# Two-layer gated mixer on 8 cores: first weights ahead of tile 1's x, u's head columns a block ahead, last roots on ScalarE

## The chip, the cores and the metric

The kernel runs on the 8 cores of one Trainium2 chip. Each core has TensorE (PE) for matmuls, VectorE (DVE), ScalarE (ACT) and GpSimd (POOL) for elementwise work, and SyncE (SP), which here only issues DMAs. POOL issues DMAs too, all that convert float32 weights to bfloat16. The metric is the device time of the slowest core in microseconds. Within a core each engine runs its own instructions in order and waits on semaphores for the others.

## What is computed

Two layers over x of shape (2, 8192, 1024). Each layer is a pre-norm, one projection to six groups of channels, two branches, an output projection and a post-norm in front of the residual:

```python
for l in range(DEPTH):
    hn = rmsnorm(x, pre_norm[l])
    proj = jnp.einsum('bsd,dc->bsc', hn, w_in[l])
    ...
    y_a = b_a * causal_depthwise_conv3(c_a * h_a, conv_w[l], conv_b[l])
    y_a = y_a * jax.nn.silu(z_a)
    y_b = multiscale_pool(u_b, w_pool[l], pool_scale[l]) * jax.nn.silu(z_b)
    y = jnp.concatenate([y_a, y_b], axis=-1)
    out = jnp.einsum('bsc,cd->bsd', y, w_out[l])
    x = x + rmsnorm(out, post_norm[l])
return x
```

`rmsnorm` multiplies by `rsqrt(mean(x*x) + 1e-6)` and a gain. The convolution looks back 2 tokens; `multiscale_pool` subtracts u from its trailing mean over 2, 4, 8 or 16 tokens and applies a 128 x 128 map to each of four groups of channels.

## The kernel before

**Tiling.** Each core takes 2048 tokens of one batch row and 32 tokens of halo before them, since the second layer's inputs look back too. The 2080 tokens are cut into five tiles of 416, 384, 384, 512 and 384 tokens (`WIDTHS`); each tile into parts of 128 tokens (tile 0 has a part of 32, the halo, ahead of three full ones). Layer 0 runs over all tiles, then layer 1. Tokens lie on the free axis, channels on the partitions.

**Stages.** `plan_stages` writes one list of stages, and every engine walks this same list and runs what it has to do for each. A stage is (kind, l, j or part, i), with layer l, channel block j of four, tile i. For a part: PQ (ScalarE, squares with their sum), PR (POOL, mean and root by `pow`), XT (VectorE, scaled x in bfloat16), then either TR (TensorE transposes and ScalarE copies to `xs`; tiles 0 and 1 of layer 0, `by_pe`) or a DMA transpose. For a block (l, j, i): BU projects u, AC and AH project c and h, AT is the convolution, BZ and AZ project the gates (`sz`, SiLU on ScalarE), BP is the map of the pooling, AB projects b and closes the block with the product `y` on POOL (L846). UH is the head of u, 16 columns ahead of the tile: a memset (L835) for tile 0, a copy of the tile before (L838) for others; it is POOL's alone. The additions of the pooling (L714, VectorE) need `u` (copied by ScalarE, L628) and this head. BP (L559) waits for `pb`, which VectorE makes from them; for tile 0 it is closed by `corr` (L730) and L735, which read `par_sb`. For the output of a part: OM (L578), two groups of eight matmuls to 512 columns, with squares on ScalarE (L646) and `og` on VectorE (L754); OR (L811, L814), the root on POOL; OX (L764), the residual.

**Order.** `group(stage)` appends a stage, counts the due times in `due` down by one and appends what has come due. In layer 0 the blocks of tiles 0 and 1 alternate: (0, j, 0), (0, j, 1). At the start the parts of tile 0 are normed and transposed, between them WM fills TensorE with small matmuls; then BU of block (0, 0, 0), then the transposes of tile 1 (dues 1 to 3), then AC.

**Loads.** LX is a load of a tile's x on SP's queue; the one of tile 1 also issues `par` (L461) behind its x. LQ loads one of six groups of block 0's weights (L781, POOL), LW the weights of another block in two DMAs (L788, L791), LO half of the output weights (L795), LG a gain. LX of tile 2 waits for the larger half of block 1's weights:

```python
if kind == "LX":
    if i == 2:
        e.wait_ge(d_wa[1], 16)
    ...
    if i == 1:
        e.dma_start(out=par_sb[:], in_=par[:, :]).then_inc(d_par, 16)
```

There are eight PSUM banks, one per group in turn; a group waits until the one eight before it has been read.

Of the kernel before, what the change touches and what calls it, by code (L numbers as in the profile page):

```python
# [8 lines left out]
ALU = mybir.AluOpType  # L9
# [63 lines left out]

def halves_of(l, p, i):

    return 2 if (l, i) == (DEPTH - 1, NT - 1) and p == len(PARTS[i]) - 1 else 1


def plan_stages():
# [4 lines left out]
    blocks_left = [True]  # L84

# [3 lines left out]
    def group(stage):  # L89

        put(stage)
        if stage[0] == "OM" and stage[2] % 2 == 1:
            part = (stage[1], stage[2] // 2, stage[3])
            due.append([1, ("OR",) + part])
            due.append([3 if blocks_left else 2, ("OX",) + part])
        for d in due:
            d[0] -= 1
        while any(d[0] <= 0 for d in due):
            ready = next(d for d in due if d[0] <= 0)
            due.remove(ready)  # L100
            if ready[1][0] == "TR":
                group(ready[1])
            else:
                put(ready[1])
# [9 lines left out]
    def block(l, j, i, oms, parts, first=False):  # L114


        for n, p in enumerate(parts):
            norm(*p, 1 + 2 * n)
        places = 2 if first else 3
        n = [len(oms) * k // places for k in range(places + 1)]  # L120
        chunks = [oms[n[k]:n[k + 1]] for k in range(places)]
        put(("UH", l, j, i))
        group(("BU", l, j, i))
        group(("AC", l, j, i))
        group(("AH", l, j, i))
        put(("AT", l, j, i))
        if not first:
            for s in chunks.pop(0):
                group(s)
        group(("BZ", l, j, i))  # L130
        for s in chunks.pop(0):
            group(s)
        group(("AZ", l, j, i))
        group(("BP", l, j, i))
        group(("AB", l, j, i))
        for s in chunks.pop(0):
            group(s)

    def last_block(l, j, i):

        put(("UH", l, j, i))
# [25 lines left out]
    put(("LX", 0, 0, 0), ("LX", 0, 0, 1))  # L167
# [7 lines left out]
    put(("TR", 0, 2, 0), ("WM", 0, 10, 0), ("LQ", 0, Q_ZB, 0), ("TR", 0, 3, 0), ("WM", 0, 4, 0))  # L175
    early(0, 1)
    put(("LQ", 0, Q_Z, 0), ("LQ", 0, Q_B, 0))
    early(1, 1)
    put(("LW", 0, 1, 0))
    due.append([1, ("TR", 0, 0, 1)])  # L180
    due.append([1, ("PQ", 0, 2, 1)])
    due.append([1, ("PR", 0, 2, 1)])
    due.append([1, ("XT", 0, 2, 1)])
    due.append([2, ("TR", 0, 1, 1)])
    due.append([2, ("LW", 0, 2, 0)])
    due.append([3, ("LW", 0, 3, 0)])
    due.append([3, ("TR", 0, 2, 1)])
    due.append([4, ("LO", 0, 0, 0)])
    due.append([9, ("LO", 0, 1, 0)])
# [7 lines left out]
    tiles = [(l, i) for l in range(DEPTH) for i in range(NT)]  # L197
# [35 lines left out]
def build_nc():  # L233
# [23 lines left out]
    nOX = count("OX")  # L257
    silus = list(nSilu)
# [15 lines left out]
    with contextlib.ExitStack() as es:  # L274
# [54 lines left out]
        power_set = sem("power_set")  # L329
        group_done = sem("group_done")  # L330
# [12 lines left out]
        post_rstd = sem("post_rstd")  # L343
        x_added = sem("x_added")
# [18 lines left out]
        def first_out(l, i):  # L363


            return HALO * l if i == 0 else 0
# [78 lines left out]
        with nc.Block() as block:  # L445
            @block.sync
            def _(e):
                n = 0
                for s in plan:
                    kind, l, p, i = s  # L450
                    if kind == "LX":
                        if i == 2:
# [34 lines left out]
            def _(e):  # L487
# [37 lines left out]
                e.wait_ge(ident_set, 1)  # L525
                for s in plan:
# [122 lines left out]

            @block.vector  # L650
            def _(e):
                n_corr = 0
                for s in plan:
# [103 lines left out]
                    elif kind == "OX":  # L757
                        n = nOX[s]
                        rows, r = PARTS[i][b][1], halves_of(l, b, i)
                        e.wait_ge(post_rstd, n)  # L760
# [8 lines left out]
            def _(e):  # L769
                e.memset(ones_sb[:], 1.0).then_inc(ones_set, 1)  # L770
                e.memset(power_sb[:], -0.5).then_inc(power_set, 1)
                e.wait_ge(ones_set, 1)
# [3 lines left out]
                for s in plan:  # L776
# [29 lines left out]
                    elif kind == "OR":  # L806
                        n = nOR[s]
                        rows = PARTS[i][b][1]
                        st = post_sb[0:rows, n - 1, :]
                        e.wait_ge(om_summed, 2 * n)  # L810
# [131 lines left out]
```

## Time and profile before

| | us |
|---|---|
| median of 3 runs | 503.15 (502.88 to 503.72) |
| profiled execution | 502.16 |
| its span on the slowest core, core 2 | 500.6 |
| spans of the 8 cores | 497.5 to 500.6 |
| TensorE busy on core 2 | 468.7 (94%) |
| VectorE, ScalarE, POOL busy | 323.5 (65%), 189.3 (38%), 178.1 (36%) |

The span is that of the instructions of one core; the time of a run holds some 1.6 us more. Busy time counts the work of an engine, and idle time has a releaser: what it waited for last. A matmul's shape is given as weights and output, so 128x416 is 416 columns of tokens. The granted clock is TensorE's: 1.00 is 2.4 GHz, 0.50 is 1.2 GHz.

### The profile page before, as it was taken

The page shows a single profiled execution, that of the slowest core. Times are in us where ns is not written, and L with a number is a line of the kernel's source. Part 1 is how long each engine was busy: PE and PEld are TensorE (multiplying, and loading weights), DVE is VectorE, ACT ScalarE, POOL GpSimd, SP SyncE. Part 2 cuts the span into 40 slices and gives each one's busy share as a digit, 9 for nine tenths or more (in the row PEclk, how much of TensorE's full clock was granted, in tenths as well). Part 3 has the DMA queues.
Part 4 walks back from the last instruction along what each step waited for, and adds up shares of the span by engine and source line. Part 5 has one row for each costly group of instructions (what it writes and reads, how often), then busy time and mean ns, then how long its engine had stood idle before and what let it go on. Part 6 is the DMA issues. An engine that isn't in the chain of part 4 may idle for free.

```text
span 500.6 us, 9467 instructions; the slowest of 8 cores (497.5 to 500.6 us)
## 1 busy us (share of the span) xinstructions
PE 468.7 (94%) x2543; PEld 252.1 (50%) x2576; DVE 323.5 (65%) x490; ACT 189.3 (38%) x409; POOL 178.1 (36%) x350
## 2 busy tenths in 40 slices
PE   1569999999999999999999979999999999999995
PEld 1435555555554444555555535555555444455552
DVE  1344666875777666776666766677876677556656
ACT  3642333443325333452243424335442444233332
POOL 2452132452424433352244324434532434222212
PEclk9979999999999999999999989999999999999998
DMA  7899993185110002015779576021322031101114
GB/s 211 182 153 179 208 200 60 36 257 88 22 23 1 23 21 65 0 28 98 128 121 156 90 137 117 22 65 53 111 70 65 21 65 63 41 3 45 43 43 168
DMA packets 37043, 43.58 MB, mean 87 GB/s; under 512 B 28896, under 2 KB 29152, under 8 KB 35584
## 3 DMA queue, kind: packets, MB, share of 16 engines
q0 software_dynamic: 3728, 17.04, 21.1%
q1 hardware_dynamic: 33264, 25.95, 18.9%
q8 instruction: 22, 0.36, 0.3%
q14 instruction: 29, 0.24, 0.2%
HBM read 44.75 MB, written 8.39 MB: 106 GB/s over the span
## 4 chain that ended last, share of the span: by engine, by line
PE 81%; DVE 5%; issue 4%; POOL 4%; ACT 2%; DMA 2%; DVEq 1%; POOLq 0%; SPq 0%; ACTq 0%
PE bank L520 60%; PE bank L578 19%; DMA x_sb<-x_in 2%; DVE s L714 2%; PE bank L559 1%; ACT squares L646 1%; POOL y L846 1%; DVE xt L666 1%; ACT squares L599 1%; PE bank L535 1%; POOL pre L804 1%; DVE c L697 1%; DVE pb L721 0%; POOL post L814 0%; DVE x_sb L764 0%
## 5 line engine op out<-in xcount | busy, mean ns | idle before, releaser
L520 PE MATMUL bank<-xs,win 128*128 128x384 bf16 (+3 forms) x1912 | 354.6, 340 | 1.5 <-ACT xs L604 1.1
L520 PEld LDWEIGHTS bank<-xs,win 128*128 128x128 bf16 x1920 | 188.8, 98 | 155.5 <-issue 5.6
L578 PE MATMUL bank<-wout,y 128*128 128x512 bf16 (+1 forms) x503 | 118.2, 379 | 1.3
L846 POOL TENSOR_TENSOR y<-c,sz 128x384 bf16<-128x384 f32 (+2 forms) x40 | 42.4, 1059 | 174.9 <-DVE c L697 139.4
L618 ACT ACTIVATE c<-ch,par_sb 128x384 f32<-128x384 f32 (+2 forms) x40 | 29.2, 731 | 145.0 <-DVE ch L679 145.0
L578 PEld LDWEIGHTS bank<-wout,y 128*128 128x128 bf16 (+1 forms) x528 | 51.6, 98 | 57.9 <-issue 0.3
L754 DVE TENSOR_TENSOR og<-bank,gpost 128x512 f32<-128x512 f32 (+1 forms) x66 | 45.2, 687 | 39.0 <-ACT squares L646 38.7
L646 ACT ACTIVATE squares<-bank 128x512 bf16<-128x512 f32 (+1 forms) x66 | 39.2, 593 | 73.0 <-PE bank L578 73.0
L690 DVE SCALAR_TENSOR_TENSOR c<-ch,par_sb,c 128x384 f32<-128x384 f32 (+2 forms) x80 | 51.7, 646 | 21.0 <-ACT c L618 16.8
L714 DVE TENSOR_TENSOR s<-u 128x384 f32<-128x384 f32 (+11 forms) x40 | 23.9, 597 | 59.3 <-POOL u L838 36.3
L666 DVE SCALAR_TENSOR_TENSOR xt<-x_sb,pre,gpre 128x1024 bf16<-128x1024 f32 x32 | 41.0, 1280 | 18.0 <-POOL pre L804 9.1
L829 POOL COPY ccarry<-ch 128x2 f32<-128x2 f32 x32 | 23.5, 733 | 78.3 <-DVE ch L679 78.2
L639 ACT ACTIVATE sz<-bank 128x384 f32<-128x384 f32 (+2 forms) x80 | 39.5, 503 | 12.8 <-PE bank L520 12.7
L764 DVE SCALAR_TENSOR_TENSOR x_sb<-og,post,x_sb 128x1024 f32<-128x1024 f32 (+1 forms) x33 | 41.0, 1246 | 0.4 <-POOL post L814 0.4
L714 DVE TENSOR_TENSOR s<-s 128x384 f32<-128x384 f32 (+11 forms) x60 | 35.6, 593 | 6.2
L628 ACT ACTIVATE u<-bank 128x384 f32<-128x384 f32 (+3 forms) x40 | 20.6, 515 | 44.1 <-PE bank L520 44.1
L599 ACT ACTIVATE squares<-x_sb 128x1024 bf16<-128x1024 f32 x32 | 33.6, 1049 | 5.0 <-DMA x_sb<-x_in 4.8
L804 POOL TENSOR_TENSOR pre<-pre,power 128x1 f32<-128x1 f32 (+1 forms) x34 | 30.6, 901 | 5.6 <-POOL pre L801 0.9
L744 DVE SCALAR_TENSOR_TENSOR y<-bank,par_sb,sz 128x384 bf16<-128x384 f32 (+2 forms) x40 | 25.6, 640 | 6.2 <-PE bank L578 4.5
L721 DVE SCALAR_TENSOR_TENSOR pb<-s,u 128x384 bf16<-128x384 f32 (+2 forms) x40 | 23.5, 588 | 7.1 <-DVE s L714 6.1
L697 DVE TENSOR_TENSOR c<-c,bank 128x384 f32<-128x384 f32 (+2 forms) x40 | 23.1, 577 | 7.5 <-PE bank L520 7.4
L679 DVE TENSOR_TENSOR ch<-c,bank 128x384 f32<-128x384 f32 (+3 forms) x40 | 23.2, 581 | 6.7 <-PE bank L520 6.3
(38 smaller groups left out, 178.1 us busy)
## 6 DMA issues: line engine op xcount, KB each, us to landing
x_sb<-x_in SPq DMA_DIRECT2D x16, 512.0 KB, 10.9
o<-x_sb SPq DMA_DIRECT2D x15, 512.0 KB, 2.6
win<-w_in POOLq DMA_DIRECT2D x7, 1024.0 KB, 13.3
wout<-w_out POOLq DMA_DIRECT2D x4, 1024.0 KB, 29.2
win<-w_in POOLq DMA_DIRECT2D x7, 512.0 KB, 7.5
win<-w_in POOLq DMA_DIRECT2D x6, 256.0 KB, 7.9
gpre<-gains SPq DMA_DIRECT2D x2, 512.0 KB, 5.4
gpost<-gains SPq DMA_DIRECT2D x2, 512.0 KB, 17.8
```

Source lines behind the costliest of these rows:

```text
L520: mm = e.matmul(b[:, f:w], lhsT=win_sb[j][:, q, k, :], rhs=xs_of(l, i)[:, k, f:w], start=(k == 0), stop=(k == KC - 1))
L578: mm = e.matmul(bank[0:rows, :], lhsT=y_of(l, i)[:, k, at:at + rows], rhs=wout_sb[:, h, k, :], start=(k == order[0]), stop=(k == order[-1]))
L599: e.activation(out=squares_sb[0:rows, :], in_=x_of(b, i), func=AF.Square, scale=1.0 / 32, accum_out=pre_sb[0:rows, nPQ[s] - 1, 0:1]).then_ ...
L639: e.activation(out=sz_sb[n % 3][:, fo:w], in_=bank_of(s)[:, fo:w], func=AF.Silu).then_inc(silu_done, 1)
L646: e.activation(out=squares_sb[0:rows, HALF * (b % 2):HALF * (b % 2) + HALF], in_=bank_of(s)[0:rows, :], func=AF.Square, scale=1.0 / 32, ac ...
L666: e.scalar_tensor_tensor(out=xt_sb[n % 2][0:rows, :], in0=x_of(b, i), scalar=pre_sb[0:rows, q - 1, 2:3], op0=ALU.mult, in1=gpre_sb[0:rows, :],
L690: e.scalar_tensor_tensor(out=c_sb[n % 2][:, fo:w], in0=ch_sb[n % 2][:, tap + fo:tap + w], scalar=pc(base + PC_CW + tap * 4 + b), op0=ALU.mult,
L714: e.tensor_tensor(out=dst[:, at:UH + w], in0=src[:, at:UH + w], in1=src[:, at - h:UH + w - h], op=ALU.add).then_inc(add_done, 1)
L754: e.tensor_tensor(out=og_sb[n % 2][0:rows, HALF * h:HALF * h + HALF], in0=bank_of(s)[0:rows, :], in1=gpost_sb[0:rows, HALF * h:HALF * h + ...
L764: e.scalar_tensor_tensor(out=x_of(b, i)[:, cols], in0=og_sb[n % 2][0:rows, cols], scalar=post_sb[0:rows, n - 1, 3:4], op0=ALU.mult, in1=x_ ...
L804: e.tensor_tensor(out=st[:, 2:3], in0=st[:, 1:2], in1=power_sb[0:rows, :], op=ALU.pow).then_inc(pre_rstd, 1)
L846: e.tensor_tensor(out=y_of(l, i)[:, b, fo:w], in0=c_sb[n % 2][:, fo:w], in1=sz_sb[z % 3][:, fo:w], op=ALU.mult).then_inc(ya_done, 1)
```

## The change

- SP waits for the first of block 0's weights (`d_w0[Q_U]`) before it issues tile 1's x, and so `par`. The last two groups of block 0's weights (LQ of Q_Z and Q_B) come directly behind Q_ZB in POOL's order, not behind a root of tile 1.
- BU, AC, AH, BZ, AZ, BP and AB of block (0, 0, 0) take their due times with tile 1's norms and transposes in between: TR of part 0 stands behind BZ, of part 1 behind AZ, of part 2 behind BP. A TR that comes due is now put without counting the due times down. LW of blocks 1 to 3 and both LO have later due times. The last WM has six matmuls, not four.
- UH of a block stands between AZ and BP of the block before it; the first one at the very start.
- `first_out` of layer 0, tile 0 is 16, not 0: Z, ZB, B and BP leave out the first 16 halo tokens, and POOL sets these columns of `y` to zero.
- For the last tile of layer 1 the root of the post-norm runs on ScalarE as Ln (POOL's mean as its bias) and Exp of -0.5 times that.

Leaving out declarations:

```diff
@@ -71,6 +71,11 @@
     return (1, 2, 3, 0) if (l, i) == (DEPTH - 1, NT - 1) else (0, 1, 2, 3)
 
 
+def root_on_act(l, i):
+
+    return (l, i) == (DEPTH - 1, NT - 1)
+
+
 def halves_of(l, p, i):
 
     return 2 if (l, i) == (DEPTH - 1, NT - 1) and p == len(PARTS[i]) - 1 else 1
@@ -82,6 +87,10 @@
     order = []
     due = []
     blocks_left = [True]
+    tiles = [(l, i) for l in range(DEPTH) for i in range(NT)]
+    blocks = [(0, j, i) for j in range(NJ) for i in range(2)]
+    blocks += [(l, j, i) for l, i in tiles[2:] for j in blocks_of(l, i)]
+    following = [blocks[n + 1:n + 2] for n in range(len(blocks))]
 
     def put(*stages):
         order.extend(stages)
@@ -98,10 +107,7 @@
         while any(d[0] <= 0 for d in due):
             ready = next(d for d in due if d[0] <= 0)
             due.remove(ready)
-            if ready[1][0] == "TR":
-                group(ready[1])
-            else:
-                put(ready[1])
+            put(ready[1])
 
     def norm(l, p, i, at):
 
@@ -119,7 +125,6 @@
         places = 2 if first else 3
         n = [len(oms) * k // places for k in range(places + 1)]
         chunks = [oms[n[k]:n[k + 1]] for k in range(places)]
-        put(("UH", l, j, i))
         group(("BU", l, j, i))
         group(("AC", l, j, i))
         group(("AH", l, j, i))
@@ -131,6 +136,7 @@
         for s in chunks.pop(0):
             group(s)
         group(("AZ", l, j, i))
+        put(*[("UH",) + b for b in following.pop(0)])
         group(("BP", l, j, i))
         group(("AB", l, j, i))
         for s in chunks.pop(0):
@@ -138,7 +144,6 @@
 
     def last_block(l, j, i):
 
-        put(("UH", l, j, i))
         group(("BU", l, j, i))
         group(("AC", l, j, i))
         group(("AH", l, j, i))
@@ -164,7 +169,7 @@
 
         put(("PQ", 0, p, i), ("PR", 0, p, i), ("XT", 0, p, i))
 
-    put(("LX", 0, 0, 0), ("LX", 0, 0, 1))
+    put(("LX", 0, 0, 0), ("LX", 0, 0, 1), ("UH",) + blocks[0])
     early(1, 0)
     put(("LQ", 0, Q_U, 0))
     early(0, 0)
@@ -172,21 +177,20 @@
     early(2, 0)
     put(("LQ", 0, Q_H, 0), ("PQ", 0, 3, 0), ("PR", 0, 3, 0))
     put(("TR", 0, 1, 0), ("WM", 0, 8, 0), ("TR", 0, 0, 0), ("WM", 0, 10, 0), ("XT", 0, 3, 0))
-    put(("TR", 0, 2, 0), ("WM", 0, 10, 0), ("LQ", 0, Q_ZB, 0), ("TR", 0, 3, 0), ("WM", 0, 4, 0))
-    early(0, 1)
+    put(("TR", 0, 2, 0), ("WM", 0, 10, 0), ("LQ", 0, Q_ZB, 0), ("TR", 0, 3, 0), ("WM", 0, 6, 0))
     put(("LQ", 0, Q_Z, 0), ("LQ", 0, Q_B, 0))
-    early(1, 1)
-    put(("LW", 0, 1, 0))
-    due.append([1, ("TR", 0, 0, 1)])
-    due.append([1, ("PQ", 0, 2, 1)])
-    due.append([1, ("PR", 0, 2, 1)])
-    due.append([1, ("XT", 0, 2, 1)])
-    due.append([2, ("TR", 0, 1, 1)])
-    due.append([2, ("LW", 0, 2, 0)])
-    due.append([3, ("LW", 0, 3, 0)])
-    due.append([3, ("TR", 0, 2, 1)])
-    due.append([4, ("LO", 0, 0, 0)])
-    due.append([9, ("LO", 0, 1, 0)])
+    for at, p in ((2, 0), (3, 1), (5, 2)):
+        due.append([at, ("PQ", 0, p, 1)])
+        due.append([at, ("PR", 0, p, 1)])
+        due.append([at, ("XT", 0, p, 1)])
+    due.append([3, ("LW", 0, 1, 0)])
+    due.append([4, ("TR", 0, 0, 1)])
+    due.append([5, ("TR", 0, 1, 1)])
+    due.append([5, ("LW", 0, 2, 0)])
+    due.append([6, ("TR", 0, 2, 1)])
+    due.append([7, ("LW", 0, 3, 0)])
+    due.append([8, ("LO", 0, 0, 0)])
+    due.append([14, ("LO", 0, 1, 0)])
     third = norms_of(0, 2)
     out = out_of(0, 0)
     put(("LX", 0, 0, 2), ("LG", 0, 1, 0))
@@ -194,7 +198,6 @@
         block(0, j, 0, [], third[j - 2] if j >= 2 else [])
         block(0, j, 1, out[0:4] if j == NJ - 1 else [], third[2] if j == NJ - 1 else [], first=True)
     put(("LX", 0, 0, 3), ("LX", 0, 0, 4))
-    tiles = [(l, i) for l in range(DEPTH) for i in range(NT)]
     for n in range(2, len(tiles)):
         l, i = tiles[n]
         pre = norms_of(*(tiles[n + 1] if n + 1 < len(tiles) else (DEPTH, 0)))
@@ -255,6 +258,7 @@
     nOM = count("OM")
     nOR = count("OR")
     nOX = count("OX")
+    nRA = {s: n + 1 for n, s in enumerate(s for s in nOR if root_on_act(s[1], s[3]))}
     silus = list(nSilu)
     turned = list(nXT)
     results = list(nOX)
...
@@ -362,8 +369,7 @@
 
         def first_out(l, i):
 
-
-            return HALO * l if i == 0 else 0
+            return HALO // 2 * (l + 1) if i == 0 else 0
 
         def pc(c):
             return par_sb[:, c:c + 1]
@@ -449,6 +455,8 @@
                 for s in plan:
                     kind, l, p, i = s
                     if kind == "LX":
+                        if i == 1:
+                            e.wait_ge(d_w0[Q_U], 16)
                         if i == 2:
                             e.wait_ge(d_wa[1], 16)
                         for p in ((1, 0, 2, 3) if i == 0 else range(len(PARTS[i]))):
@@ -523,6 +531,7 @@
 
                 e.wait_ge(ones_set, 1)
                 e.wait_ge(ident_set, 1)
+                e.wait_ge(halo_set, 1)
                 for s in plan:
                     kind, l, b, i = s
                     fi, fo = first_in(l, i), first_out(l, i)
@@ -646,6 +655,15 @@
                         e.activation(out=squares_sb[0:rows, HALF * (b % 2):HALF * (b % 2) + HALF], in_=bank_of(s)[0:rows, :], func=AF.Square,
                                      scale=1.0 / 32,
                                      accum_out=post_sb[0:rows, at, b % 2:b % 2 + 1]).then_inc(om_summed, 1)
+
+                    elif kind == "OR" and root_on_act(l, i):
+                        n = nOR[s]
+                        st = post_sb[:, n - 1, :]
+                        e.wait_ge(om_summed, 2 * n)
+                        e.wait_ge(post_mean, n)
+                        e.activation(out=st[:, 1:2], in_=st[:, 1:2], func=AF.Ln, bias=st[:, 2:3]).then_inc(post_ln, 1)
+                        e.wait_ge(post_ln, nRA[s])
+                        e.activation(out=st[:, 3:4], in_=st[:, 1:2], func=AF.Exp, scale=-0.5).then_inc(post_rstd_act, 1)
 
             @block.vector
             def _(e):
@@ -757,7 +775,10 @@
                     elif kind == "OX":
                         n = nOX[s]
                         rows, r = PARTS[i][b][1], halves_of(l, b, i)
-                        e.wait_ge(post_rstd, n)
+                        if root_on_act(l, i):
+                            e.wait_ge(post_rstd_act, nRA[("OR", l, b, i)])
+                        else:
+                            e.wait_ge(post_rstd, n)
                         e.wait_ge(og_done, 2 * n)
                         for h in range(r):
                             cols = slice(D // r * h, D // r * (h + 1))
@@ -769,6 +790,7 @@
             def _(e):
                 e.memset(ones_sb[:], 1.0).then_inc(ones_set, 1)
                 e.memset(power_sb[:], -0.5).then_inc(power_set, 1)
+                e.memset(y_of(0, 0)[:, :, 0:HALO // 2], 0.0).then_inc(halo_set, 1)
                 e.wait_ge(ones_set, 1)
                 e.affine_select(out=ident_sb[:], in_=ones_sb[:], pattern=[[-1, 128]], compare_op=ALU.is_equal, fill=0.0,
                                 base=0, channel_multiplier=1).then_inc(ident_set, 1)
@@ -807,6 +829,11 @@
                         n = nOR[s]
                         rows = PARTS[i][b][1]
                         st = post_sb[0:rows, n - 1, :]
+                        if root_on_act(l, i):
+                            e.wait_ge(om_summed, 2 * n - 1)
+                            e.tensor_scalar(out=st[:, 2:3], in0=st[:, 0:1], scalar1=1.0, scalar2=EPS, op0=ALU.mult,
+                                            op1=ALU.add).then_inc(post_mean, 1)
+                            continue
                         e.wait_ge(om_summed, 2 * n)
                         e.tensor_scalar(out=st[:, 2:3], in0=st[:, 0:1], scalar1=st[:, 1:2], scalar2=EPS, op0=ALU.add,
                                         op1=ALU.add).then_inc(post_mean, 1)
```

## Rows read from the trace of the kernel before

**Rows 1.** Spans and granted clock by core: us, mean clock.

```profile
core 0: 498.5 us, clock 0.988
...
core 2: 500.6 us, clock 0.983
```

**Rows 2.** Who TensorE waited for, 31 us to the end: us, times, longest.

```profile
PE bank L559 <- DVE pb L735: 3.6, 2, 3.3
```

**Rows 3.** Stretches, core 2: length; busy by engine (instructions), clock, DMA share, GB/s.

```profile
33.10:295.80 262.70, 259.35 (x1409) 139.06 (x1424) 176.41 (x275) 98.74 (x218) 97.10 (x186) 1.00 0.48 93
295.90:302.70 6.80, 5.72 (x19) 2.72 (x20) 4.75 (x9) 1.46 (x3) 0.72 (x2) 0.50 1.03 152
...
26.30:33.00 6.70, 3.66 (x22) 2.46 (x23) 3.37 (x6) 2.90 (x4) 4.64 (x11) 0.50 1.08 159
```

**Rows 4.** The same view for core 0 after its low clock.

```profile
299.30:302.70 3.40, 3.40 (x23) 2.04 (x22) 1.79 (x4) 1.91 (x4) 1.33 (x3) 1.00 0.96 145
```

**Rows 5.** Timeline, core 2: start, duration, engine, line, operation, [idle <-releaser].

```profile
288.61 0.50 ACT L628 ACTIVATE u<-bank 128x400 f32<-128x400 f32 x1 [0.67 <-PE bank L520]
...
289.18 0.68 DVE L754 TENSOR_TENSOR og<-bank,gpost 128x512 f32<-128x512 f32 x1
289.53 1.00 POOL L846 TENSOR_TENSOR y<-c,sz 128x384 bf16<-128x384 f32 x1 [3.06 <-DVE c L697]
...
291.59 1.18 POOL L795 DMA_DIRECT2D wout<-w_out  x2
292.75 0.14 POOL L835 MEMSET u<- 128x16 f32 x1
...
293.06 0.58 DVE L714 TENSOR_TENSOR s<-u 128x398 f32<-128x398 f32 x1 [3.21 <-POOL u L835]
...
296.98 0.48 PE L559 MATMUL bank<-pb,wpool 128*128 128x384 bf16 x1 [3.27 <-DVE pb L735]
```

**Rows 6.** TensorE's timeline at the start.

```profile
20.87 1.57 PE L520 MATMUL bank<-xs,win 128*128 128x416 bf16 x8 [1.12 <-ACT xs L604]
24.39 0.61 PE L535 MATMUL bank<-ident,xt 128*128 128x128 bf16 x8 [1.95 <-DVE xt L666]
...
30.35 1.01 PE L535 MATMUL bank<-ident,xt 128*128 128x128 bf16 x8 [2.16 <-DVE xt L666]
```

**Rows 7.** VectorE's and ScalarE's timeline at the start.

```profile
28.15 0.17 DVE L730 TENSOR_TENSOR corr<-s,par_sb 128x16 f32<-128x16 f32 x1
...
28.92 1.28 DVE L666 SCALAR_TENSOR_TENSOR xt<-x_sb,pre,gpre 128x1024 bf16<-128x1024 f32 x1 [0.25 <-POOL pre L804]
...
40.88 0.49 ACT L628 ACTIVATE u<-bank 128x384 f32<-128x384 f32 x1 [2.37 <-PE bank L520]
```

**Rows 8.** L781: issue to landing, all six, then the first (issued 7.92).

```profile
DMA to landing us min/median/max: 6.1/7.9/9.9
...
DMA to landing us min/median/max: 9.5/9.5/9.5
```

**Rows 9.** L461 (par, issued at 5.41): issue to landing.

```profile
DMA to landing us min/median/max: 17.0/17.0/17.0
```

**Rows 10.** L791, block 1, issued at 26.08: issue to landing.

```profile
DMA to landing us min/median/max: 15.4/15.4/15.4
```

**Rows 11.** The chain that ended last, a stretch of 384-column matmuls.

```profile
119.16 5.20 PE bank L520 x32
```

**Rows 12.** The timeline's end.

```profile
494.68 0.60 ACT L646 ACTIVATE squares<-bank 128x512 bf16<-128x512 f32 x1 [1.04 <-PE bank L578]
495.17 0.19 ACT L646 ACTIVATION_READ_ACCUMULATOR squares<-bank 128x1 f32 x1
...
495.68 0.68 DVE L754 TENSOR_TENSOR og<-bank,gpost 128x512 f32<-128x512 f32 x1
...
496.81 1.42 DVE L764 SCALAR_TENSOR_TENSOR x_sb<-og,post,x_sb 128x512 f32<-128x512 f32 x2 [0.45 <-POOL post L814]
```

**Rows 13.** The timeline's one table load.

```profile
1.34 1.28 ACT L586 ACT_TABLE_LOAD   x1 [1.34 <-POOL ones L770]
```

More of the change, by code:

```diff
@@ L329, in build_nc @@
         power_set = sem("power_set")
+        halo_set = sem("halo_set")
         group_done = sem("group_done")
@@ L343, in build_nc @@
         post_rstd = sem("post_rstd")
+        post_ln = sem("post_ln")
+        post_rstd_act = sem("post_rstd_act")
         x_added = sem("x_added")
```

## The prediction

> **What bounds the kernel now.** The page first: the profiled execution spans 500.6 us on core 2, the slowest [rows 1], and TensorE is busy in 94% of it. So the next view is who TensorE waited for. From 31 us to the end it shows one releaser, `pb` at L735, with 3.6 us in two waits, the longest 3.3 us [rows 2]. The table of stretches adds the clock: between 33 and 296 us TensorE is granted full speed, 2.4 GHz, and in two stretches half of it, 1.2 GHz: 26.3 to 33.0 us, behind the idle time of the start, and 295.9 to 302.7 us, behind the 3.3 us wait [rows 3]. In the second one core 0 was back at full speed from 299.3 us [rows 4]. So what a change can win lies at three places: the start (the first projection of tile 0 runs at 20.87 us, the next one only behind the last transposes of tile 1 at 30.35 us) [rows 6], the wait near 294 us with its low clock, and the tail behind the last matmul. Anywhere else an earlier helper frees nothing, since TensorE does not wait.
>
> **Part 1, the head of u a block ahead.** The timeline around the long wait shows its cause. ScalarE has `u` of block (1, 3, 0) copied at 288.61 + 0.50 = 289.11 us, and VectorE is free after `og` at 289.18 + 0.68 = 289.86. But the first addition L714 starts at 293.06, because it also needs the two head columns' memset L835, and that stands in POOL's order behind `y` L846 (289.53 to 290.53), a root, and the two issues of `wout` (291.59 to 292.77) [rows 5]. The change puts this UH between AZ and BP of the block before, ahead of that `y`. POOL idles 3.06 us before `y` [rows 5], so the memset is done by 289.5, and its wait (`pb_done` of two blocks back) is long met. L714 then starts at 289.9, 3.1 to 3.2 us earlier. From its start to BP took 296.98 - 293.06 = 3.92 us, so `pb` is ready at 293.8. TensorE reached BP at 296.98 - 3.27 = 293.71 [rows 5]. What is left of the wait is about 0.1 us: **-3.2 us**. What is late next is TensorE itself. In the other 30-odd blocks the head moves the same way and gains nothing, as TensorE had no wait there; the added load on POOL is nil, as the copies are the same. Their `usaved` wait is on a copy POOL has already done in its own order.
>
> The low clock goes with the wait. For core 2 that was 6.8 us at half speed: 3.4 us of work lost. On core 0 it was 3.4 us: 1.7 us lost [rows 3, 4]. The time is that of the slowest core, and core 2 (500.6) stood 2.1 us above core 0 (498.5) [rows 1], so I take **-3.4 us**, with -1.7 us as the other end.
>
> **Part 2, 16 columns fewer.** Z, ZB and B of layer 0, tile 0 shrink from 416 to 400 columns: 3 x 8 x 4 = 96 matmuls. 32 matmuls of 384 columns take 5.20 us on the chain [rows 11]: 0.423 ns a column, so 96 x 16 x 0.423 = **-0.65 us**; four BPs add 0.03. The new memset of 16 columns of `y` lies on an idle POOL before 2 us.
>
> **Part 3, last roots on ScalarE.** At the end the last square's sum is read at 495.17 + 0.19 = 495.36 us and VectorE adds from 496.81, after 0.45 us of waiting for POOL [rows 12]. Now Ln and Exp follow on ScalarE, each about as long as that 0.19 us read, with a hop of about 0.1 each: done near 496.0. But VectorE ends its own `og` at 495.68 + 0.68 = 496.36, which becomes the last wait. So the add starts at about 496.45: **-0.35 us**. The cost is table loads. The trace has one, 1.28 us [rows 13]. Ln needs another; it falls at the first of the three roots near 488.6 us (the last one is at 495.4, two matmul groups of 1.73 us to each). ScalarE idles 1.04 us ahead of each square [rows 12], four squares follow, and the last of them isn't late: it hides. Were Ln and Exp each to need a load every time, the last part would carry 2 x 1.28 us: +1.9 us in place of -0.35. I take one load. The Trainium skill ("ScalarE: Activation LUTs", Table sets: the hidden batching unit) says that one set holds both ln and exp, so ln followed by exp costs one load; no row here shows it, and the same page puts a switch at about 2.7 us with its drain, which would hide as well.
>
> **Part 4, the start.** Before, tile 1's x lands early and its norms and transposes stand between BU and AC of tile 0. Now BU, AC, AH and BZ of tile 0 run back to back, 8 x 0.176 = 1.41 us each, 20.87 to 26.5 us on core 2, and the transposes come in between BZ and AB. Two new bounds arise.
>
> (a) SP waits for the first weights (Q_U) before it issues tile 1's x, and **`par` is issued behind these** in the same loop. Q_U was issued at 7.92 and landed 9.5 us later, at 17.4; the quickest of the six took 6.1 us [rows 8]. Without tile 1's x beside it: 14.0 to 17.4, I take 15.5. By the sizes of its transfers (512 KB each for `gpre` and six parts of x, 128 for the halo, 52 for `par`) 3764 KB went through SP's queue until `par` landed at 5.41 + 17.0 = 22.4 us [rows 9], 21.3 us after the first issue: 177 KB/us. Tile 1's three parts and `par` are 1588 KB: 9.0 us, plus some 1.6 us to start. So `par` lands at 24.6 to 28.0, I take P = 26.5. VectorE needs it for `corr` L730, which it would reach at about 24.8. XT of tile 1, AH and everything else of VectorE are queued behind that.
>
> (b) From P: `corr` to XT 0.77 us and XT to its transposes 1.43 [rows 6, 7]: first transposes at P + 2.2. From the first to the last transposes of tile 1 it took 30.35 - 24.39 = 5.96 us through copy, squares, roots and XT [rows 6]; now the squares stand behind AZ's SiLU, some 1.3 us later: 7.25. AB and the last copy: 2.4. BU of tile 1 thus starts at P + 11.85 and its copy 1.56 later, at P + 13.4 = 39.9 us, against 40.88 in the row [rows 7]: -1.0 if the clock stays high. But TensorE stands idle from 26.5 to 28.7 and again before the last transposes, as it did before the low clock of 26.3 us. Each of AZ and AB costs 1.41 us more at 1.2 GHz; one and a half of these, +2.1. Sum for the start **+1.1 us**, from -2.7 (P does not bind, full clock: 24.8 + 13.4 = 38.2) to +3.7 (P = 28.0 and 3.2 us of cold work).
>
> POOL's order moves too: the first LW issue goes from 26 us to behind the second root of tile 1, about P + 4.5 = 31. Its larger half took 15.4 us [rows 10]: landed by 46.5, wanted by AC of block (0, 1, 0), 49 to 50 us. It hides, with 3 us of cover. The weights of blocks 2 and 3 and tile 2's x keep more.
>
> **Sum:** -3.2 - 3.4 - 0.65 - 0.35 + 1.1 = -6.5 us: span 494.1. The profiled execution itself took 502.16 us, 1.56 more than its span; the median is 503.15, 0.99 above it. I carry the difference over: **496.6 us**.
>
> **Rivals.** (1) `par` is not late: Q_U comes at 14 and x runs at the rate it had alone, so the start gives back up to 2.7 us: 492.8, typically 493.5. For it: 15 us of weights and x then share fewer bytes; against: Q_U's own 9.5 us. By the Trainium skill ("DMA: Bandwidth & Descriptors", Anatomy of one DMA) a software-queue transfer of this size takes about 3.2 us; with that Q_U would land at 11.1 and this rival would be certain, but the row says 9.5 us. (2) The wait near 294 us goes only in part, because VectorE takes other work first or the clock falls all the same behind the next thing that is late: 3.4 us, or 3.4 and half of the 3.2, stay: 500.0 to 501.6, and more where the start costs more too. Against it: the only late input in the row is the memset. (3) Slower than before: the DMA queue runs dry near 29 us and block 1's weights come late. It decides from a landing behind 50 us and then costs 1 us per us; to pass the 6.5 us won it must land at 57 to 58, so take 27 us in place of 15.4: 504.5. The weights of block 3 took longer than that, but queued behind 6 MB; this one is first. (4) The roots reload tables each time: +2.3 us on the sum, 498.9.
>
> **Chances.** Forecast case (494.9 to 498.7) 0.52; rival 1 0.24; rival 2 0.12; rival 4 0.07; rival 3 0.05. The range 493.2 to 500.2 leaves out half of rival 1's low end, most of rival 2 and rival 3. About 0.2% (1 us) is what a measurement of this kernel tells from no change. Faster by over that: 0.88; within it 0.07, from rival 2 with a dear start and the mild end of 3; slower 0.05.
>
> **What would show it.** Right: no wait of L559 over 0.5 us near 290, clock 1.00 from 40 us to the tail on all cores; L730 of the first block late and waiting for `par`, with the `u` copy of tile 1 between 39.5 and 43 us; one more table load near 480 to 490; the last add at about 0.1 us behind `og`. Wrong: `corr` runs at 24.8 (step 4a), low clock after 290 (part 1), TensorE waits for `win` near 48 us (4b's cover), or a table load behind the last square (part 3).

## The result, and the profile after

| | before | after |
|---|---|---|
| median, us | 503.42 (4 runs, 502.88 to 503.72) | 501.01 (4 runs, 500.46 to 501.15) |
| ratio to before | 1 | 0.9951 (0.9934 to 0.9968) |
| span of the profiled execution, slowest core | 500.6 (core 2) | 499.6 (core 3) |

The change makes the kernel 2.4 us faster; 6.5 us was forecast, with a range that ended at 500.2. So it went the way that was forecast, by well under half of it, and the time lies 0.8 us above the range. Among the runs of the experiments, one of the run with `par` first, one of the run with u's head early alone and one of the kernel before took 592, 589 and 559 us, with a mean granted clock of 0.82 to 0.92 on the cores of one die and 0.98 to 0.99 on the other; no ratio below holds them, and they move a median by under 0.1 us.

The spans by core, beside [rows 1]:

```profile
core 0: 496.5 us, clock 0.988
...
core 2: 498.9 us, clock 0.985
core 3: 499.6 us, clock 0.985
core 4: 499.1 us, clock 0.983
...
core 7: 495.3 us, clock 0.987
```

From the page, the busy time of TensorE and the chain that ended last:

```profile
PE 472.7 (95%) x2578; PEld 253.2 (51%) x2578; DVE 328.7 (66%) x490; ACT 193.7 (39%) x416; POOL 186.9 (37%) x348
...
PE bank L528 67%; PE bank L587 22%; DMA par_sb<-par 3%; PE bank L568 1%; DMA win<-w_in 1%; DMA x_sb<-x_in 1%; DVE xt L684 1%; ACT squares L655 0%; PE bank L544 0%; DVE x_sb L785 0%; ACT squares L608 0%; DVE og L772 0%; ACT L664 0%; SPq L465 0%; POOL pre L826 0%
```

The new entry is `par_sb<-par` with 3% of the span, 16 us: the wait for the constants of convolution and pooling. The table of waits of TensorE from 31 us on, beside [rows 2]: the wait for `pb` is gone, and another is there, for `xt`, the scaled x of tile 1.

```profile
PE bank L544 <- DVE xt L684: 7.0, 2, 3.8
```

The timeline around the place of the old 3.3 us wait, beside [rows 5]:

```profile
289.32 0.11 POOL L862 MEMSET u<- 128x16 f32 x1
...
294.15 0.51 ACT L637 ACTIVATE u<-bank 128x400 f32<-128x400 f32 x1 [0.72 <-PE bank L528]
...
294.56 1.18 POOL L817 DMA_DIRECT2D wout<-w_out  x2
294.89 0.57 DVE L732 TENSOR_TENSOR s<-u 128x398 f32<-128x398 f32 x1 [0.53 <-ACT u L637]
...
298.48 0.17 DVE L753 TENSOR_TENSOR pb<-corr,u 128x16 bf16<-128x16 f32 x1 [0.17 <-DVE corr L748]
...
299.09 0.33 PE L568 MATMUL bank<-pb,wpool 128*128 128x384 bf16 x1
```

The memset of the head is done at 289.4, 5 us ahead of need. L732, the first addition, starts 0.23 us after `u` is copied (294.66), no longer behind POOL's `wout` issues, `pb` is ready at 298.65, and BP runs at 299.09 without a wait.

Now the start on core 3, the slowest, beside [rows 6, 7]:

```profile
7.40 0.76 POOL L803 DMA_DIRECT2D win<-w_in  x1
...
14.75 0.50 SPq L469 DMA_DIRECT2D par_sb<-par  x1
...
23.49 0.52 ACT L637 ACTIVATE u<-bank 128x416 f32<-128x416 f32 x1 [3.31 <-PE bank L528]
...
24.87 0.58 DVE L739 SCALAR_TENSOR_TENSOR pb<-s,u 128x400 bf16<-128x400 f32 x1
...
28.06 0.57 POOL L826 TENSOR_TENSOR pre<-pre,power 128x1 f32<-128x1 f32 x1
...
30.67 0.17 DVE L748 TENSOR_TENSOR corr<-s,par_sb 128x16 f32<-128x16 f32 x1 [5.23 <-DMA par_sb<-par]
...
31.27 1.28 DVE L684 SCALAR_TENSOR_TENSOR xt<-x_sb,pre,gpre 128x1024 bf16<-128x1024 f32 x1
...
32.81 1.01 PE L544 MATMUL bank<-ident,xt 128*128 128x128 bf16 x8 [3.19 <-DVE xt L684]
...
40.77 1.01 PE L544 MATMUL bank<-ident,xt 128*128 128x128 bf16 x8 [3.82 <-DVE xt L684]
...
46.67 0.49 ACT L637 ACTIVATE u<-bank 128x384 f32<-128x384 f32 x1 [3.77 <-PE bank L528]
```

and the same stretch of the chain that ended last (start, length, what):

```profile
7.40 5.96 DMA win<-w_in
...
14.75 15.83 DMA par_sb<-par
...
31.27 1.30 DVE xt L684
...
39.23 1.30 DVE xt L684
```

It reads: the first weights are issued at 7.40 and land 5.96 us later, SP then issues three parts of x and, at 14.75, `par`. That lands 15.8 us after its issue, at 30.6. VectorE had its first `pb` at 25.45, and the root for XT of tile 1 was ready at 28.63, yet both `corr` (30.67) and XT (31.27) stand behind `par`. The u copy of tile 1 comes at 46.67; before it came at 40.88 [rows 7].

The stretches of core 3 (columns as in [rows 3]) show where the clock was below 1.00:

```profile
115.40:120.00 4.60, 4.60 (x21) 2.07 (x19) 3.96 (x6) 1.94 (x6) 1.79 (x3) 0.81 1.15 277
294.00:303.00 9.00, 9.00 (x57) 5.34 (x56) 6.72 (x13) 3.25 (x7) 2.54 (x7) 1.00 0.73 137
32.40:35.70 3.30, 2.89 (x15) 1.80 (x16) 1.76 (x3) 2.02 (x3) 2.03 (x5) 0.50 0.00 0
39.20:46.00 6.80, 5.23 (x22) 2.90 (x23) 2.40 (x3) 1.02 (x1) 2.04 (x4) 0.50 1.03 143
```

Half speed for 3.3 and 6.8 us in the start; full speed near 294 us. The first line, 0.81 for some 4.7 us, is new; it is taken up at the end.

**One table for all that follows.** The u copy of tile 1 cuts each core's span in two: what the start took, and the rest. Over the eight cores of a profiled execution:

| kernel | `corr` runs | u copy of tile 1 | from there to the end |
|---|---|---|---|
| before | 26.2 to 28.2 | 39.3 to 40.9 | 458.3 to 458.7; 459.7 and 459.9 on cores 2, 5 |
| after | 28.4 to 31.1 | 43.1 to 46.9 | 452.1 to 452.3; 452.9 to 453.0 on cores 0 to 3 |

In what follows "the rest" is the last column. Core by core the rest won 5.3 to 7.7 us and the start lost 2.5 to 7.4.

### The profile page after: what moved, and what is told of

The parts are those of the page before. It is cut to its first block, busy times and chain, and to the rows that moved or that the text cites. A ratio compares the mean times of both kernels' runs of the same rounds, so it can differ in the third digit from the quotient of the medians.

```text
span 499.6 us, 9517 instructions; the slowest of 8 cores (495.3 to 499.6 us)
## 1 busy us (share of the span) xinstructions
PE 472.7 (95%) x2578; PEld 253.2 (51%) x2578; DVE 328.7 (66%) x490; ACT 193.7 (39%) x416; POOL 186.9 (37%) x348
## 4 chain that ended last, share of the span: by engine, by line
PE 90%; DMA 5%; DVE 1%; ACT 1%; issue 1%; POOL 0%; SPq 0%; DVEq 0%; ACTq 0%; POOLq 0%
PE bank L528 67%; PE bank L587 22%; DMA par_sb<-par 3%; PE bank L568 1%; DMA win<-w_in 1%; DMA x_sb<-x_in 1%; DVE xt L684 1%; ACT squares L655 0%; PE bank L544 0%; DVE x_sb L785 0%; ACT squares L608 0%; DVE og L772 0%; ACT L664 0%; SPq L465 0%; POOL pre L826 0%
## 5 line engine op out<-in xcount | busy, mean ns | idle before, releaser
L587 PE MATMUL bank<-wout,y 128*128 128x512 bf16 (+1 forms) x528 | 123.5, 380 | 0.0
L873 POOL TENSOR_TENSOR y<-c,sz 128x384 bf16<-128x384 f32 (+2 forms) x40 | 43.1, 1078 | 163.6 <-DVE c L715 149.2
L708 DVE SCALAR_TENSOR_TENSOR c<-ch,par_sb,c 128x384 f32<-128x384 f32 (+2 forms) x80 | 51.5, 643 | 20.0 <-ACT c L627 15.8
L732 DVE TENSOR_TENSOR s<-u 128x384 f32<-128x384 f32 (+11 forms) x40 | 26.6, 664 | 34.3 <-ACT u L637 34.3
L648 ACT ACTIVATE sz<-bank 128x384 f32<-128x384 f32 (+2 forms) x80 | 39.5, 503 | 15.4 <-PE bank L528 15.0
L856 POOL COPY ccarry<-ch 128x2 f32<-128x2 f32 x32 | 19.8, 620 | 65.7 <-DVE ch L697 65.1
L732 DVE TENSOR_TENSOR s<-s 128x384 f32<-128x384 f32 (+11 forms) x60 | 36.1, 602 | 6.2
L739 DVE SCALAR_TENSOR_TENSOR pb<-s,u 128x384 bf16<-128x384 f32 (+2 forms) x40 | 24.5, 613 | 7.1 <-DVE s L732 6.1
L620 ACT ACTIVATE c<-bank 128x384 f32<-128x384 f32 (+3 forms) x40 | 20.5, 512 | 15.3 <-PE bank L528 15.1
```

The source lines that it names most:

```text
L587: mm = e.matmul(bank[0:rows, :], lhsT=y_of(l, i)[:, k, at:at + rows], rhs=wout_sb[:, h, k, :], start=(k == order[0]), stop=(k == order[-1]))
L648: e.activation(out=sz_sb[n % 3][:, fo:w], in_=bank_of(s)[:, fo:w], func=AF.Silu).then_inc(silu_done, 1)
L708: e.scalar_tensor_tensor(out=c_sb[n % 2][:, fo:w], in0=ch_sb[n % 2][:, tap + fo:tap + w], scalar=pc(base + PC_CW + tap * 4 + b), op0=ALU.mult,
L732: e.tensor_tensor(out=dst[:, at:UH + w], in0=src[:, at:UH + w], in1=src[:, at - h:UH + w - h], op=ALU.add).then_inc(add_done, 1)
L873: e.tensor_tensor(out=y_of(l, i)[:, b, fo:w], in0=c_sb[n % 2][:, fo:w], in1=sz_sb[z % 3][:, fo:w], op=ALU.mult).then_inc(ya_done, 1)
```

## The experiments

All edits are against the changed kernel, unless it is said otherwise. "The start put back" is the first one below. "Ratio" is to the kernel before on the same chip, which took 502.4 to 502.7 us. The changed kernel itself was measured in another set, beside 503.4 us for the kernel before, and not again beside the experiments. So a difference to it is 1.2 to 1.6 us smaller by the ratios than by the medians, and both are given.

**The start put back** (e2_start_undone).

```diff
-    for at, p in ((2, 0), (3, 1), (5, 2)):
-        due.append([at, ("PQ", 0, p, 1)])
...
+    early(0, 1)
+    put(("LQ", 0, Q_Z, 0), ("LQ", 0, Q_B, 0))
+    early(1, 1)
+    put(("LW", 0, 1, 0))
+    due.append([1, ("TR", 0, 0, 1)])
...
-                        if i == 1:
-                            e.wait_ge(d_w0[Q_U], 16)
```

> The changed kernel with the whole start put back (no wait of SP for the first weights, due times and order of tile 1's norms, transposes and loads as before); u's head early, 16 columns fewer and the last roots on ScalarE stay. Theory A (parts 1 to 3 gave what they should, and the start alone ate it): u copy of tile 1 at 39.3 to 41 us as before, 452.1 to 452.3 us from there to the end of the span, time 495.0 to 496.5 us. Rival (the parts only look good because the start had moved the later work): a wait of TensorE or a low clock near 290 us comes back and the time is above 498.

495.40 us, ratio 0.9863 (0.9849 to 0.9876). u copy of tile 1 at 38.4 to 42.1, rest 452.1 to 452.2 on all cores. The other three parts together give 7.2 us. The start of the change costs 5.6 us by the medians, 4.4 by the ratios (0.9951 and 0.9863); the u copy of the latest core moved from 46.9 to 42.1.

**`par` ahead of SP's wait** (e1_par_first).

```diff
                         if i == 1:
+                            e.dma_start(out=par_sb[:], in_=par[:, :]).then_inc(d_par, 16)
                             e.wait_ge(d_w0[Q_U], 16)
...
-                        if i == 1:
-                            e.dma_start(out=par_sb[:], in_=par[:, :]).then_inc(d_par, 16)
```

> The changed kernel, but `par` is issued ahead of SP's wait for the first weights, tile 1's x still behind it. Theory A (what the start lost is `par`, queued behind tile 1's x: VectorE stood until it landed at 28.4 to 31.1 us): `corr` of the first block runs at 24 to 26 us on every core, XT of tile 1 starts once its root is there (28 to 29 us), and the u copy of tile 1 comes 2 to 3 us earlier than the 43.1 to 46.9 us of the changed kernel; time 498.0 to 499.5 us. Theory B (tile 1's x itself, or the new order of the stages with its low clock, costs it all the same): `corr` is early, the u copy moves by under 1 us, time 500.3 to 501.2.

496.77 us, ratio 0.990 (0.988 to 0.9919): 4.2 us by the medians, 2.6 by the ratios, for one transfer of 52 KB moved ahead of 1.5 MB; the time is below my 498.0 to 499.5. `corr` ran at 22.8 to 25.7 us, the u copy of tile 1 at 40.3 to 43.1 (the latest core 3.8 us earlier). Its timeline, core 5, one of the two slowest:

```profile
25.70 0.17 DVE L747 TENSOR_TENSOR corr<-s,par_sb 128x16 f32<-128x16 f32 x1
...
28.05 0.57 POOL L825 TENSOR_TENSOR pre<-pre,power 128x1 f32<-128x1 f32 x1
...
28.87 1.28 DVE L683 SCALAR_TENSOR_TENSOR xt<-x_sb,pre,gpre 128x1024 bf16<-128x1024 f32 x1 [2.66 <-POOL pre L825]
...
37.28 1.01 PE L543 MATMUL bank<-ident,xt 128*128 128x128 bf16 x8 [2.74 <-DVE xt L683]
...
43.04 0.49 ACT L636 ACTIVATE u<-bank 128x384 f32<-128x384 f32 x1 [3.62 <-PE bank L527]
```

`corr` waits for nothing now, and XT starts 0.26 us behind its root (28.62). What is left, 1.4 us against the old start, lies behind `par`: on this core the root exists only then because the squares stand behind the c copy in ScalarE's order, and the last transposes come at 37.28. On the eight cores XT starts at 25.2 to 28.9 us and the u copy comes 13.8 to 17.3 us behind it; where XT is early, a later link is late.

**No wait of SP** (e4_no_sp_wait).

```diff
-                        if i == 1:
-                            e.wait_ge(d_w0[Q_U], 16)
```

> The changed kernel, but SP doesn't wait for the first weights: tile 1's x and `par` go out at once, as before; order of all stages as in the change. Theory A (the late `par` and x are the cost, the new order of stages is a gain by itself): `par` lands near 23, `corr` at 23 to 25, the first transposes of tile 1 at 27 to 28.5, u copy of tile 1 at 39 to 41.5 us, time 495.0 to 497.5 us. Theory B (the interleaved order with its idle stretches and low clock is the cost): u copy still at 43 us or later, time above 499.

496.93 us, ratio 0.9891 (0.9875 to 0.9907), u copy at 39.9 to 43.4. With tile 1's x out at once and `par` behind it, landed by 23.5 to 25.0 us, the time is that of the run with `par` first. So the first weights' priority is worth nothing measurable, and both kernels keep about 1.5 us of loss against the start put back. What they still share with the change is the order of the stages and of POOL's loads; which of the two it is was not split. Neither theory had it whole: the late `par` was most of it, the order the rest.

**Two weight groups late** (e11_two_weights_late), one look.

```diff
-    put(("LQ", 0, Q_Z, 0), ("LQ", 0, Q_B, 0))
...
+        if p == 0:
+            due.append([at, ("LQ", 0, Q_Z, 0)])
+            due.append([at, ("LQ", 0, Q_B, 0)])
```

> The changed kernel, but the weights of Z and B go out behind the first root of tile 1 (about 27 us), not at 17 us; SP's wait and `par` as in the change. Theory (`par` and x took 14 to 16 us from issue to landing because five weight transfers run beside them): `par` lands 1.5 to 3 us sooner, at 26.5 to 29. Rival (the weights beside it don't matter, SP's own queue needs its 14 us): landing still at 28.4 to 31.1 us. The time itself tells nothing here, since AZ then waits for its weights.

The pool weights go with them, as POOL issues these directly behind B's: three transfers of the same size are moved away. From issue to landing of `par`, first in the changed kernel (core 3), then here (core 0):

```profile
DMA to landing us min/median/max: 15.8/15.8/15.8
```

```profile
DMA to landing us min/median/max: 12.4/12.4/12.4
```

14.0 to 16.1 us on the eight cores became 9.9 to 12.4. My 10.6 us was counted from Q_U's landing, where x's issues begin. So counted, the change took 15.4 to 17.6 us, with five weight groups (all issued by 17.6 us) and the pool weights beside x and `par`; this run, with three groups, took 11.7 to 13.8. The transfers beside it are most of what was missing, and 1 to 3 us stay even without them. (500.88 us in one run, which tells nothing of the time: AZ then waits 2.9 us for its own weights on core 0.)

**The clock held up by filler** (e8_par_first_fill): in the run with `par` first, 6, 6 and 14 small matmuls ahead of the three transposes of tile 1, into the bank that these then overwrite.

```diff
+                    if s in FILL:
+                        bank = free_bank(s)
+                        for _ in range(FILL[s]):
+                            e.matmul(bank[:, 0:128], lhsT=ones_sb[:], rhs=ones_sb[:], start=True, stop=True)
```

> The changed kernel with `par` ahead of SP's wait, as the first run, and small matmuls (6, 6 and 14 of 128 columns, whose result is overwritten) ahead of the three transposes of tile 1, to keep TensorE busy while it waits. Theory C (the low clock is an own term of the start's loss, some 1.5 us): the low stretches of 33 to 42 us go or shorten on most cores, u copy 1 to 2 us earlier than 40.3 to 43.1, time 495.3 to 496.2 us. Rival (the low clock falls into time that waits anyway, or the filler itself comes late): 496.5 to 498 us.

496.92 us, ratio 0.9895 (0.9872 to 0.9917); `par` first had 496.77. The low stretches behind the start fell from 3.4 to 10.2 us a core to 0 to 3.4, and the mean u copy from 41.95 to 40.67 us, but the latest core's went only from 43.1 to 42.5. The time is the slowest core's, and that one waited 2.7 us for weights and 2.5 for `xt`. The low clock is a real term per core, and this run doesn't show that it sets the time: I had 495.3 to 496.2 for that, and the runs, from 495.3 to 498.8, don't decide more.

**AC, AH and BZ between the transposes** (e7_groups_between). The start put back, and:

```diff
+    put(("BU", 0, 0, 0), ("AC", 0, 0, 0), ("TR", 0, 0, 1), ("PQ", 0, 2, 1), ("PR", 0, 2, 1), ("XT", 0, 2, 1))
+    put(("AH", 0, 0, 0), ("TR", 0, 1, 1), ("BZ", 0, 0, 0), ("LW", 0, 2, 0), ("LW", 0, 3, 0), ("TR", 0, 2, 1))
+    put(("LO", 0, 0, 0), ("AT", 0, 0, 0), ("AZ", 0, 0, 0))
...
+    put(("BP", 0, 0, 0), ("LO", 0, 1, 0), ("AB", 0, 0, 0))
```

> The changed kernel with the start put back, but AC, AH and BZ of block (0, 0, 0) each stand ahead of or between the three transposes of tile 1, where TensorE idles about 2 us each; tile 1's norms keep their early places. Theory (what makes the start long is the chain of squares, root, XT and transposes of tile 1, so projections put into its gaps are free, while the change put them ahead of the chain and made it later): last transposes of tile 1 stay at 28 to 31 us, u copy of tile 1 at 34 to 37 us in place of 38.4 to 42.1, time 490.0 to 492.0 us. Rival (block 1's weights or VectorE's queue then become the bound): u copy earlier, but a wait of TensorE of 2 us or more between 36 and 60 us, 493.5 us or more.

**490.41 us**, ratio 0.9768 (0.9752 to 0.9783): 12 us faster than before, and faster than the change by 10.6 us (medians) or 9.2 (ratios). TensorE's timeline at the start, core 0:

```profile
18.98 1.57 PE L526 MATMUL bank<-xs,win 128*128 128x416 bf16 x8 [1.03 <-ACT xs L611]
22.65 1.57 PE L526 MATMUL bank<-xs,win 128*128 128x416 bf16 x8 [2.11 <-DMA win<-w_in]
24.06 0.61 PE L542 MATMUL bank<-ident,xt 128*128 128x128 bf16 x8
24.50 1.57 PE L526 MATMUL bank<-xs,win 128*128 128x416 bf16 x8
25.91 0.61 PE L542 MATMUL bank<-ident,xt 128*128 128x128 bf16 x8
26.36 1.52 PE L526 MATMUL bank<-xs,win 128*128 128x400 bf16 x8
29.67 0.61 PE L542 MATMUL bank<-ident,xt 128*128 128x128 bf16 x8 [1.80 <-DVE xt L682]
...
31.47 0.33 PE L566 MATMUL bank<-pb,wpool 128*128 128x400 bf16 x1
```

The last transposes stay at 29.67 (before: 30.35 on core 2, 28.61 on core 0), and three groups of eight now fill the time ahead of them. BP runs at 31.47; the u copy of tile 1 comes at 34.4 to 36.4 us on the eight cores. The clock is 0.996 to 0.999 on all of them. That is the idea of the change, with the chain of tile 1 left where it was.

**The same with the transfers moved too** (e9_groups_between_2): `par` first, SP's wait only ahead of the last part of tile 1's x, the pool weights behind Q_ZB.

```diff
+                            if (i, p) == (1, 2):
+                                e.wait_ge(d_w0[Q_U], 16)
...
-                        if b == Q_B:
+                        if b == Q_ZB:
```

> The version with AC, AH and BZ between the transposes, and in it `par` first, SP's wait for the first weights ahead of the last part of tile 1's x alone, and the pool weights issued ahead of Z's and B's. Theory (what is left there are waits of up to 1.0 us for C's weights and 1.6 us for the pool weights): both go, u copy of tile 1 at 33.5 to 35.5 us in place of 34.4 to 36.4, time 489.2 to 490.2 us. Rival (the transfers are bound by their sum, and what comes sooner makes another late): 490.2 to 491.5 us.

491.46 us, ratio 0.9777 (0.9764 to 0.9791), u copy at 34.2 to 37.4: no gain. The wait for the pool weights went, and on the slowest core the last transposes came at 30.85 and a stretch of half clock behind them. What took the gain back isn't shown.

**u's head late again** (e3_uh_late).

```diff
-        put(*[("UH",) + b for b in following.pop(0)])
...
+        put(("UH", l, j, i))
```

> The changed kernel with u's head back at the start of its own block. Theory (the 3.3 us wait near 294 us and the low clock behind it come from the head's place in POOL's order alone): the wait of BP for `pb` of block (1, 3, 0) is back with 3.3 us, the clock falls to half for 3.4 or 6.8 us behind it, 501.0 + 3.3 + 1.7 to 3.4 = 506.0 to 507.7 us. Rival (the wait went for another reason, the shifted start): no wait near 295 us and 501 us.

506.28 us, ratio 1.007 (1.0056 to 1.0084). The wait is back, as TensorE's table of waits from 31 us shows:

```profile
PE bank L569 <- DVE pb L754: 3.3, 1, 3.3
```

with half clock for 3.4 or 6.8 us behind it on every core; from the u copy to the end 457.0 to 459.0 us.

**u's head early, and nothing else** (e5_uh_only): the kernel before with part 1.

```diff
+        put(*[("UH",) + b for b in following.pop(0)])
...
-        put(("UH", l, j, i))
```

> The kernel before with nothing but u's head a block ahead. Theory: the whole of the 3.3 us wait near 294 us and the low clock behind it goes, from the u copy of tile 1 to the end 458.3 (or 459.8 on cores with the long low clock) becomes 453.1 to 453.3 on all cores; time 502.6 less 5.0 to 6.5, 496.1 to 497.6 us. Rival (part of what the version with the start undone won came from the 16 columns and the tail, more than 1.0 us): 498 us or more.

496.94 us, ratio 0.989 (0.9877 to 0.9904). The rest is 452.9 to 453.1 us on all cores, against 458.3 and 459.9: 5.3 to 6.8 us, from 40 memsets and copies that take no time from anyone.

**The last roots on POOL** (e6_roots_on_pool): the start put back, and `root_on_act` never true.

```diff
-    return (l, i) == (DEPTH - 1, NT - 1)
+    return False
```

> The changed kernel with the start put back, as the run before, and the last three roots on POOL again. Theory (the tail was bounded by `og`, so ScalarE's roots gave 0.35 us): from the u copy of tile 1 to the end 452.1 becomes 452.5 us; 495.8 us. Rival (the roots on ScalarE cost as much as they give, through the table load): no difference, 452.1 us.

495.54 us, ratio 0.9862 (0.9847 to 0.9878), against 495.40: the times can't tell them apart. The rest can, 452.4 to 452.7 against 452.1 to 452.2: the roots on ScalarE give 0.35 us.

**The start alone** (e10_start_alone): the kernel before with part 4. Heads, columns and roots are as before; of the three edits to the changed kernel that do this, the one of the columns:

```diff
-            return HALO // 2 * (l + 1) if i == 0 else 0
+            return HALO * l if i == 0 else 0
```

> The kernel before with the change of the start alone (SP's wait, the order and due times of tile 1's norms, transposes and loads); u's head, columns and roots as before. Theory (the start costs by itself what undoing it gave, 501.0 - 495.4 = 5.6 us, and nothing of it depends on the other parts): 502.4 + 5.6 = 507.5 to 508.5 us, u copy of tile 1 at 43 to 47.5 us. Rival (the parts interact, the start was only dear beside the early head): 504 us or less.

508.78 us, ratio 1.0119 (1.0095 to 1.0143): 6.1 us slower than before, measured beside it, u copy at 44.6 to 46.9. The loss doesn't hang on the other parts.

## Why the prediction was wrong

**Part 1, right.** -3.2 us for the wait and -3.4 for the clock on core 2: alone it gave 6.8 us on cores with the long low stretch, and 5.3 on the others, where 4.9 was my other end.

**Part 2, right.** Of the rest, 453.0 us with the early head alone and 452.5 with the 16 columns as well: -0.5 us. The rest holds three of the four blocks, 0.49 of the forecast 0.65.

**Part 3, right.** The tail, beside [rows 12, 13]:

```profile
487.56 0.19 ACT L655 ACTIVATION_READ_ACCUMULATOR squares<-bank 128x1 f32 x1
487.88 1.28 ACT L664 ACT_TABLE_LOAD   x1
...
489.18 0.30 ACT L664 ACTIVATE post<-post 128x1 f32<-128x1 f32 x1
...
494.81 0.29 ACT L664 ACTIVATE post<-post 128x1 f32<-128x1 f32 x1
494.97 0.68 DVE L772 TENSOR_TENSOR og<-bank,gpost 128x512 f32<-128x512 f32 x1
495.19 0.20 ACT L666 ACTIVATE post<-post 128x1 f32<-128x1 f32 x1
...
495.76 1.42 DVE L785 SCALAR_TENSOR_TENSOR x_sb<-og,post,x_sb 128x512 f32<-128x512 f32 x2
```

One table load of 1.28 us at 487.88, ahead of the first Ln, and ScalarE late for the two squares behind it, not for the last two. The last Ln and Exp end at 495.39, `og` at 495.65, and the add starts at 495.76, 0.11 us behind it. The run with the roots on POOL gives the size: -0.35 us, as forecast. The Trainium skill ("ScalarE: Activation LUTs", Table sets: the hidden batching unit) has ln and exp in one set; the trace agrees, with one load for three pairs. Its 1.4 us of drain per load (What ACT_TABLE_LOAD costs) isn't seen: the load starts 0.13 us behind the last read and Ln 0.02 us behind the load.

**Part 4, wrong.** The step that failed is (a): "`par` lands at 24.6 to 28.0, I take P = 26.5". `corr` ran at 28.4 to 31.1, on the slowest core at 30.67, 0.1 us behind the landing. The mechanism was named: `par` is issued behind tile 1's x, and VectorE stands. The term that was mis-sized is the transfer, 9.0 + 1.6 = 10.6 us from Q_U's landing: it took 17.2 us on core 3 (13.36 to 30.58) and 15.4 to 17.6 on the eight cores. Q_U landed 2 us sooner than I took it (13.4 against 15.5), which took off part of that error.

The 9.0 came from a rate, 177 KB/us, read over a stretch in which SP's queue first ran alone and then beside up to four weight groups, issued one by one at 7.92, 11.69, 14.49 and 16.77 us. The change sends Z's and B's weights and the pool weights out by 18 us, not at 22.7 to 23.8, so they run beside x and `par` too; on core 3 the DMA engines were busy for 0.94 of the time from 17.5 to 30.6 us. The list of changes has that move of POOL's order; the working of P left it out. Moved away again, these three transfers gave back some 3.7 us of it.

A second bound was missing. With P = 26.5, XT of tile 1 should have started at 27.3. But its root was ready at 28.63 on core 3, and at 28.62 on core 5 of the run with `par` first. So on such cores the start would have lost more than forecast even with `par` in time.

Step (b) came out at nearly its sum: from `corr` to the u copy of tile 1 I had 13.4 us and 2.1 of low clock, 15.5; core 3 took 16.0, with 7.96 us from the first to the last transposes where I had 7.25. So 40.88 + 1.1 forecast, plus 4.2 of P and 0.5 of (b), is 46.7, as measured.

**The sum.** Forecast -6.5; the start +4.7 more, the new low stretch of clock in die 0 +0.8: -1.0, which is what the spans of the two profiled executions show (500.6, 499.6). The medians differ by 2.4; that new stretch is in no other profile here, and how often it falls into a run isn't known. That the kernel became faster at all is owed to parts 1 to 3; part 4 was forecast to lose 1.1 us and lost 4.4 to 6.1.

**The rivals.** Number 1 (`par` not late) fell. Its price fell too: with `par` first the kernel took 496.8 us, not 492.8 to 493.5, and the u copy of tile 1 came at 40.3 to 43.1, not at 38.2. The Trainium skill's estimate for such a transfer ("DMA: Bandwidth & Descriptors", Anatomy of one DMA), 3.2 us, is no guide to these landings: the first weights, with little beside them, took 5.0 to 7.1 us on the eight cores. Number 3 had the right place, DMA at the start, and the wrong transfer: block 1's weights never made TensorE wait. Numbers 2 and 4 didn't come; that the measured 501.0 lies within number 2's 500.0 to 501.6 is chance, as its wait and its low clock are gone. The range was too narrow on the side of P: nothing in it allowed for more transfers beside `par`.

## What to carry to other kernels

When an issue is put behind a wait, look at everything behind it in that queue's order, the smallest transfer too: 52 KB of constants behind 1.5 MB cost 2.6 to 4.2 us here, and moving one line gives them back. A rate read from the trace holds only for the mix of transfers it was read from; if the change moves others beside it, price that. And idle stretches within a chain (norm, transposes) are filled by putting work into its gaps, not by putting work ahead of it: the same three projections cost 1.4 us ahead of the chain (with the loads that were moved with them) and won 5 us between its links.

## What was not expected of the hardware

TensorE's clock was granted 0.81 from about 113 to 118 us on cores 0 and 1, 115 to 120 on 2 and 3, and on none of die 1, in the profiled execution of the changed kernel alone: 4.7 us, 0.8 us lost (452.9 against 452.1 us of rest). TensorE was busy throughout; what set it off isn't seen in any row (on core 3 the DMA engines moved 277 GB/s in it, on core 0 83). The Trainium skill ("TensorE: Matmul & The Clock Gate", Part 1: The HAM clock gate, Seeing it yourself) tells of a limit of 13/16 that takes a whole die under dense matmuls and is held while the load lasts. The trace of this execution agrees on the level and on the die, and not on the holding: on core 3 the same load ran at 1.00 from 46 to 115 us and again from 120 us to the tail.
